# Spreading per-token norms over partitions by ScalarE copies and transposes instead of products with the identity

## The chip, the core and the metric

The kernel runs on one core of a Trainium2 chip. The metric is the device time of one execution in microseconds, lower is better. TensorE is called PE below, VectorE DVE, ScalarE ACT, GpSimd POOL and SyncE SP.

## What is computed

Two transformer blocks run one behind the other on 512 tokens of width 1024. The change lies in the second block, in its gated delta rule group and in the norm of both groups' outputs. Cut to that:

```python
def l2norm(x):
    return x * lax.rsqrt(jnp.sum(x * x, axis=-1, keepdims=True) + EPS)

def gated_deltanet_group(q, k, v, z, bb, aa, conv_w, a_log, dt_bias, out_gain):
    b, t, _ = q.shape
    qkv = jax.nn.silu(causal_depthwise_conv(jnp.concatenate([q, k, v], -1), conv_w))
    q, k, v = jnp.split(qkv, [DN_QK, 2 * DN_QK], axis=-1)
    q = l2norm(q.reshape(b, t, DN_HEADS, DN_HEAD_K).astype(jnp.float32)) * (DN_HEAD_K ** -0.5)
    k = l2norm(k.reshape(b, t, DN_HEADS, DN_HEAD_K).astype(jnp.float32))
...
    o = gated_delta_rule(q, k, v, g, beta)
...
    o = rmsnorm(o, out_gain) * jax.nn.silu(zf)
```

The second group is a differential attention whose output goes through the same kind of norm and gate. There are four heads of 128 in each group. x @ w_out_2 of both is added to the residual stream.

## The kernel before

Activations are stored transposed: a tile is 128 features (partitions) by 512 tokens (columns), one tile per head. Weights come as 131 units of 512 KB through a ring of four slots; SP loads each unit as RAW and POOL as HI, and DVE makes LO = RAW - HI, so that a product of f32 accuracy is three fast matmuls (`three`, L574) per 128x128 block. A unit gives one tile of 24 matmuls of 512 columns. A slot is loaded again when PE has released it (`unit_done`), and PE takes a unit when DVE has made its LO (`unit_split`).

Each engine has one instruction queue and runs it in order. For the second block all of them walk through one list, `MIX2_ORDER`, and each acts on those entries that concern it. A semaphore wait therefore holds back everything later on its engine. The entries that matter here:

- `kqv` t (t = 0 to 11): PE makes the product of a tile of delta keys (0 to 3), queries (4 to 7) or values (8 to 11). DVE evicts it to CB (L1470), ACT scales one tap out of it (L1276), DVE adds three taps (L1848), ACT applies silu (L1279) and, for keys and queries, the square (L1284).
- `x2`: DVE normalises two tiles of the residual stream X (L1857), and ACT sends them to memory (L1297, the spill).
- `l2s` t (`head_sums`): PE sums the squares over the partitions (L630), which leaves a number per token with the tokens on partitions. `l2r` (once for keys, once for queries): ACT takes the root (L1326), DVE the reciprocal (L1870), into L2C, 4 columns of 128 tokens per tile.
- `l2b` t (`spread_norm`): those numbers are needed along the columns, and alike on every partition. PE multiplies the column, broadcast to 128 columns, with the identity (`over_rows`, L636): four products of 128x128 f32 per tile. DVE multiplies the tile by the bank (L1873). Spreads 0 to 3 stand behind the products of tiles 8 to 11, spread 4 right behind spread 3, spreads 5 to 7 between quarters of the value product of the attention (`dfv`), with the decays of the delta rule (`decay`: DVE L1737, L1739, then ACT's exp L1352) beside them.
- `os`, `or`, `og` (`out_sums`, root and reciprocal L1925, `spread_out`): the same for the eight output tiles. 0 to 3 are the attention's, 4 to 7 the delta rule's. With `og` goes DVE's gain and gate (L1930) and its multiply by the bank (L1933). `oh` and `ol` split the result into a high part (ACT, L1424 or L1094) and a low part (DVE, L1938 or L1942) for the last product. `zs` is ACT's silu of four gate tiles (L1403).
- `w2`: the half of an output product that needs only the attention's outputs.

The banks of spreads alternate: 2 and 3 for the keys and queries, 3 and 4 for the outputs. The names in the rows are those of the buffers: the columns L2C and OC are part of SM.

Of the kernel before, what the change touches and what calls it, by code (L numbers as in the profile page):

```python
# [7 lines left out]
F32 = mybir.dt.float32  # L8
F32R = mybir.dt.float32r
ALU = mybir.AluOpType  # L10
ACT = mybir.ActivationFunctionType
# [3 lines left out]
P = 128  # L15
T = 512
D = 1024
KC = D // P
NB = T // P
# [268 lines left out]
def build(nc, x_t, wstream, params, consts, sgw_t, sgb, out_t):  # L288
    with ExitStack() as ctx:
        here = [16512]  # L290

        def place(name, shape, dt, at=None):

            size = 4 * int(np.prod(shape[1:]))
            if at is None:
                at = here[0]
                here[0] += (size + 31) // 32 * 32
            return nc.alloc_sbuf_tensor_at(name, shape, dt, offset=at)

        def sem(name):  # L300
            return ctx.enter_context(nc.semaphore(name))
# [17 lines left out]
        KB = 1024  # L319
# [38 lines left out]
        TR = arena + 48 * KB  # L358
# [10 lines left out]
        CB = place("CB", [P, 2, T + 4], F32, TR)  # L369
        R1 = place("R1", [P, T], F32, TR + 5 * KB)  # L370
        R2 = place("R2", [P, T], F32, TR + 7 * KB)
        BR = place("BR", [P, T], F32, TR + 11 * KB)
        SQ2 = place("SQ2", [P, 2, T], F32, TR + 13 * KB)
        ZT = place("ZT", [P, 8, T], F32, TR)
        SQO = place("SQO", [P, 2, T], F32, TR + 16 * KB)
        DQ = place("DQ", [P, 4, T], F32, arena + 72 * KB)
        DK = place("DK", [P, 4, T], F32, arena + 80 * KB)
        DV = place("DV", [P, NB, 512], F32, arena + 88 * KB)
# [13 lines left out]
        PS = [ctx.enter_context(nc.psum_tensor(f"bank{b}", [P, 512], F32)) for b in range(8)]  # L392
# [16 lines left out]
        L2C = SM[:, 200:232].rearrange("p (t b) -> p t b", b=NB)  # L409
        OC = SM[:, 232:264].rearrange("p (t b) -> p t b", b=NB)  # L410

        IDENT, ONES, HALF = (CON[:, c:c + P] for c in (K_ID, K_ONE, K_HALF))
# [7 lines left out]
        def par(c, n=1, p0=0, p1=P):  # L420
            return PAR[p0:p1, c:c + n]

        def heads(ap):
# [43 lines left out]
        cv_a, cv_v, cv_s = sem("cv_a"), sem("cv_v"), sem("cv_s")  # L467
        cols_mm, cols_made = sem("cols_mm"), sem("cols_made")
        dfv_freed = sem("dfv_freed")
        l2_sq, l2_mm, l2_rt, l2_rc, l2_bc, l2_made = (  # L470
            sem(n) for n in ("l2_sq", "l2_mm", "l2_rt", "l2_rc", "l2_bc", "l2_made"))
        qn_sq, qn_mm, qn_rt, qn_rc, qn_made = (sem(n) for n in ("qn_sq", "qn_mm", "qn_rt", "qn_rc", "qn_made"))
        tk_mm, tv_mm, g_mm, aq_mm = (sem(n) for n in ("tk_mm", "tv_mm", "g_mm", "aq_mm"))
        d_made, d_exp, eg_made, kd_made, vbt_made, nt_made, qe_made = (
# [6 lines left out]
        ds_mm, dmax, dexp, dw_made = (sem(n) for n in ("ds_mm", "dmax", "dexp", "dw_made"))  # L481
        dpt_mm, dpt_freed, dpv_mm, dpv_freed = (sem(n) for n in ("dpt_mm", "dpt_freed", "dpv_mm", "dpv_freed"))
        silu_z = sem("silu_z")
        o_sq, o_mm, o_rt, o_rc, o_bc, o_made = (sem(n) for n in ("o_sq", "o_mm", "o_rt", "o_rc", "o_bc", "o_made"))

        def bank_of(g):
            return PS[g % 2]
# [4 lines left out]
        def up_bank(g):  # L492
            return PS[g % 4]
# [7 lines left out]
        def out_tile(t):  # L501

            return (DQ, QT)[t // 4][:, t % 4, :]

# [62 lines left out]
        def _(pe):  # L567
            def three(out, w, x, k, first, last, flip=False):

                (wh, wl), (xh, xl) = w, x  # L570
                for n, (a, b) in enumerate(((wh, xh), (wh, xl), (wl, xh))):
                    if flip:
                        a, b = b, a
                    mm = pe.matmul(out, a, b, start=(first and n == 0), stop=(last and n == 2))  # L574
                return mm

            def ring(u, blk, n=P):
                s = u % RING
                return HI[:, s, n * blk:n * (blk + 1)], LO[:, s, n * blk:n * (blk + 1)]
# [46 lines left out]
            def token_sums(out, src, groups=ONES[:, 0:1]):  # L626

                n = groups.shape[1]
                for b in range(NB):
                    mm = pe.matmul(out[:, n * b:n * (b + 1)], src[:, P * b:P * (b + 1)], groups, start=True, stop=True)  # L630
                return mm

            def over_rows(out, column):

                for b in range(NB):
                    mm = pe.matmul(out[:, P * b:P * (b + 1)], column(b), IDENT, start=True, stop=True)  # L636
                return mm

            def sum_squares(n):
# [148 lines left out]
            with pe.Fori(1, NFF // 2) as i:  # L788
                for q in range(4):
# [3 lines left out]
                    for k in range(KC):  # L793
                        mm = three(up_bank(g)[:, :], ring(u, k), (GH[:, k, :], GL[:, k, :]), k, k == 0, k == KC - 1)
                    mm.then_inc(unit_done, 1)
            for m in range(KC):
                pe.wait_ge(gemm_freed, G_DN + m - (1 if m else 3))
                for c in range(NFF):
                    n = NFF * m + c
# [3 lines left out]
                    if m == 0:  # L803
                        pe.wait_ge(al_made, c + 1)
                    mm = three(bank_of(G_DN + m)[:, :], ring(u, n % 8), (AH[:, c, :], AL[:, c, :]), c,
                               c == 0, c == NFF - 1)
# [22 lines left out]
                token_sums(PS[5][:, NB * t:NB * (t + 1)], SQ2[:, t % 2, :]).then_inc(l2_mm, 1)  # L829

            def spread_norm(t):
                pe.wait_ge(l2_rc, t // 4 + 1)
                if t >= 2:
                    pe.wait_ge(l2_made, t - 1)
                else:
                    pe.wait_ge(lam_exp, 1)
                over_rows(PS[2 + t % 2], lambda b: L2C[:, t, b:b + 1].to_broadcast([P, P])).then_inc(l2_bc, 1)

            def qk_sums(n):
                pe.wait_ge(qn_sq, n + 1)  # L840
# [3 lines left out]
            def blk(b):  # L844
                return slice(P * b, P * (b + 1))
# [104 lines left out]
            def df_scores(n):  # L950
                h, i = n // NB, n % NB
                pe.wait_ge(qn_made, 8)
                for c in range(2):
                    if n:
                        pe.wait_ge(dexp, 2 * n + c - 1)
                    pe.matmul(PS[c][:, 0:P * (i + 1)], DQ[64 * c:64 * c + 64, h, blk(i)],  # L956
                              DK[64 * c:64 * c + 64, h, 0:P * (i + 1)], start=True, stop=True)\
# [21 lines left out]
            def out_sums(t):  # L979
# [3 lines left out]
                elif t >= 4:  # L983
                    pe.wait_ge(o_rt, 1)
                token_sums(PS[5][:, NB * t:NB * (t + 1)], SQO[:, t % 2, :]).then_inc(o_mm, 1)

            def spread_out(t):
                pe.wait_ge(o_rc, t // 4 + 1)
                if t >= 2:
                    pe.wait_ge(o_made, t - 1)  # L990
                over_rows(PS[3 + t % 2], lambda b: OC[:, t, b:b + 1].to_broadcast([P, P])).then_inc(o_bc, 1)

            for what, n in MIX2_ORDER:
                if what == "lam":
# [30 lines left out]
                elif what == "dfqk":  # L1025
                    n, part = n
# [30 lines left out]
                elif what == "z":  # L1057
                    n, part = n
# [14 lines left out]
        def _(act):  # L1073
# [68 lines left out]
            for what, n in MIX1_ORDER:  # L1142
# [15 lines left out]
                elif what == "A":  # L1158
                    w = P * (n % 4 + 1)
                    for e in range(2):  # L1160
                        c = (2 * n + e) % 16
# [5 lines left out]
                elif what == "N":  # L1167
                    w = P * (n % 4 + 1)
                    act.wait_ge(rc_made, n + 1)
                    for e in range(2):  # L1170
                        c = (2 * n + e) % 16
                        p = P1[:, 2 * (n % 2) + e, 0:w]
                        act.wait_ge(exp_made, 2 * n + e + 1)
                        act.activation(p, p, ACT.Copy, scale=RC1[:, c:c + 1]).then_inc(p_ready, 1)
                elif what == "B":
                    p, i = n // 4, n % 4
# [68 lines left out]
            def rows(stage):  # L1245

                if stage == 0:
                    act.activation(EA[0:4, :], par(C_ALOG, 1, 0, 4), ACT.Exp).then_inc(ba_a, 1)
                    act.wait_ge(ba_v, 1)
                    act.activation(R2[0:4, :], R1[0:4, :], ACT.Abs).then_inc(ba_a, 1)  # L1250
                    act.wait_ge(ba_a, 2)
                    act.activation(R2[0:4, :], R2[0:4, :], ACT.Exp, scale=-1.0).then_inc(ba_a, 1)
                    act.wait_ge(ba_a, 3)
                    act.activation(R2[0:4, :], R2[0:4, :], ACT.Ln, bias=EPSC[0:4, 3:4]).then_inc(ba_a, 1)
                else:
                    act.wait_ge(ba_v, 2)
                    act.activation(RS[32:36, :], BR[32:36, :], ACT.Exp, scale=-1.0).then_inc(ba_a, 1)
                    act.wait_ge(ba_v, 4)
# [9 lines left out]
            for what, n in MIX2_ORDER:  # L1268
# [48 lines left out]
                elif what == "dfv" and n == KC - 1:  # L1317
                    act.wait_ge(rcol_made, 3)
                    act.wait_ge(unit_done, U_DFV + 4)
                    for b, bank in enumerate((0, 1, 6, 7)):  # L1320
                        act.activation(DV[:, b, :], PS[bank][:, :], ACT.Copy, scale=RCOL[:, b:b + 1])\
                           .then_inc(dfv_freed, 1)
                elif what == "l2r":
                    act.wait_ge(l2_mm, 4 * n + 4)

# [4 lines left out]
                elif what == "dfqk":  # L1330
# [3 lines left out]
                    if part == 0:  # L1334
                        tile = (DQ if m % 2 == 0 else DK)[:, m // 2, :]
                        act.wait_ge(gemm_freed, G_DFQK + m + 1)
# [18 lines left out]
                elif what == "X":  # L1355
                    b, l = n
# [40 lines left out]
                elif what == "C":  # L1397
                    act.wait_ge(dpv_mm, n + 1)
                    act.activation(DQ[:, n, :], PS[7][:, :], ACT.Copy).then_inc(dpv_freed, 1)
                elif what == "zs":  # L1400
# [3 lines left out]
                elif what == "os":  # L1404
# [5 lines left out]
                    if n >= 2:  # L1410
                        act.wait_ge(o_mm, n - 1)
                    act.activation(SQO[:, n % 2, :], out_tile(n), ACT.Square).then_inc(o_sq, 1)
                elif what == "or":
# [17 lines left out]
        def _(dve):  # L1431
# [274 lines left out]
            def rows(stage):  # L1706

                if stage == 0:
                    dve.tensor_scalar(R1[0:4, :], BR[0:4, :], par(C_DTB, 1, 0, 4), None, ALU.add).then_inc(ba_v, 1)
                    dve.memset(RS[:, :], 0.0).then_inc(ba_v, 1)  # L1710
                else:
                    dve.wait_ge(ba_a, 4)
                    dve.wait_ge(ba_v, 2)
                    then(dve.tensor_scalar(R1[0:4, :], R1[0:4, :], 0.0, None, ALU.max))
                    then(dve.tensor_tensor(R1[0:4, :], R1[0:4, :], R2[0:4, :], ALU.add))
                    then(dve.tensor_scalar(R1[0:4, :], R1[0:4, :], EA[0:4, :], -1.0, ALU.mult, ALU.mult))
# [85 lines left out]
            def normalise_qk(m):  # L1802
                tile = (DQ if m % 2 == 0 else DK)[:, m // 2, :]
                dve.wait_ge(qn_rc, 2 * m + 2)
# [22 lines left out]
            for what, n in MIX2_ORDER:  # L1827
# [9 lines left out]
                elif what == "ba":  # L1837
                    dve.tensor_tensor(LP[0:64, :], par(C_LAM, 2, 0, 64), par(C_LAM + 2, 2, 0, 64), ALU.mult)\
                       .then_inc(lam_prod, 1)
                    evacuate(G_BA, U_BA, BR[0:36, :], 36)  # L1840
                    then(dve.memset(CB[:, :, 0:3], 0.0))
# [32 lines left out]
                elif what == "dfqk":  # L1874
# [7 lines left out]
                    if n < 8 and part == 3:  # L1882
                        evacuate(G_DFQK + n, U_DFQK + n, (DQ if n % 2 == 0 else DK)[:, n // 2, :])
                elif what == "decay":
# [178 lines left out]
```

## Time and profile before

| | us |
|---|---|
| median of 3 runs | 1018.99 |
| lowest, highest | 1017.77, 1021.33 |
| the profiled execution | 1021.21 |
| its span, first to last instruction | 1019.5 |
| PE busy in it | 963.6 |
| DVE busy | 591.0 |
| ACT busy | 303.7 |

The profile comes from one execution of its own. PE's matmuls overlap, so their busy time is modelled, and the times from the start of one to the start of the next are what a count should use. The granted clock of PE is given as a share of 2.4 GHz; it has two levels, 1.00 and 0.50, and is 0.97 on average here.

### The profile page before, as it was taken

How to read it: one execution, taken by the hardware profiler on the slowest of the kernel's cores; microseconds unless marked ns; L12 is line 12 of the kernel's file. 1: busy time of each engine (PE TensorE's matmuls, PEld its weight loads, DVE VectorE, ACT ScalarE, POOL GpSimd, SP SyncE). 2: the span in 40 equal slices, each digit the busy share in tenths (PEclk: the TensorE clock that was granted, in tenths of full speed). 3: DMA queues.
4: the chain of work that ended last, by engine and by line, in shares of the span. 5: the costliest groups of instructions: out<-in, count | busy, mean ns of one | idle time of the engine just before them, and what ended most of it. 6: DMA issues, size and time to landing. Idle time of an engine off the chain costs nothing.

```text
span 1019.5 us, 13491 instructions
## 1 busy us (share of the span) xinstructions
PE 963.6 (95%) x4650; PEld 778.2 (76%) x4650; DVE 591.0 (58%) x985; ACT 303.7 (30%) x557; POOL 72.5 (7%) x138
## 2 busy tenths in 40 slices
PE   9997998999999999999999999899959788999998
PEld 7886776787888888888888877788738656687887
DVE  6265346365867767775434436786477877334542
ACT  6143466323222222221101117432102335312310
POOL 0000000000110110110110100000000000000000
PEclk9998999999999999999999998999979968999999
DMA  8765331375556556656656543563433300033354
GB/s 277 228 196 188 124 118 49 103 227 165 188 185 203 192 185 199 196 184 196 195 181 202 189 153 128 170 218 123 136 92 108 109 1 1 10 114 104 104 167 164
DMA packets 49613, 154.83 MB, mean 152 GB/s; under 512 B 9488, under 2 KB 10512, under 8 KB 49312
## 3 DMA queue, kind: packets, MB, share of 16 engines
q1 hardware_dynamic: 22176, 75.70, 23.2%
q0 software_dynamic: 19008, 69.21, 20.6%
q10 hardware_dynamic: 8384, 9.29, 2.8%
q8 instruction: 31, 0.51, 0.2%
q14 instruction: 14, 0.11, 0.0%
HBM read 149.70 MB, written 4.49 MB: 151 GB/s over the span
## 4 chain that ended last, share of the span: by engine, by line
PE 75%; DVE 12%; DMA 5%; ACT 4%; issue 4%; ACTq 0%; DVEq 0%; POOLq 0%; SPq 0%
PE bank L574 63%; DMA HI<-wstream 4%; DVE LO L1478 2%; PE bank L630 1%; PE bank L956 1%; PE bank L636 1%; DVE QNR L1879 1%; PE bank L732 1%; PE bank L708 1%; PE bank L946 1%; PE bank L926 1%; PE bank L722 1%; DVE KT L1848 1%; PE bank L975 1%; DVE VT L1848 1%
## 5 line engine op out<-in xcount | busy, mean ns | idle before, releaser
L574 PE MATMUL bank<-GH,HI 128*128 128x512 f32 x720 | 296.0, 411 | 6.7 <-ACT QNR L1347 2.5
L574 PE MATMUL bank<-GL,HI 128*128 128x512 f32 x720 | 285.6, 397 | 0.0
L574 PE MATMUL bank<-GH,LO 128*128 128x512 f32 x720 | 285.5, 397 | 0.0
L1478 DVE TENSOR_TENSOR LO<-RAW,HI 128x1024 fp32r<-128x1024 f32 x88 | 107.5, 1221 | 153.2 <-DMA HI<-wstream 149.0
L574 PEld LDWEIGHTS bank<-GH,HI 128*128 128x128 f32 x720 | 138.6, 193 | 38.5 <-issue 3.9
L574 PEld LDWEIGHTS bank<-GH,LO 128*128 128x128 f32 x720 | 138.3, 192 | 30.5
L574 PEld LDWEIGHTS bank<-GL,HI 128*128 128x128 f32 x720 | 138.5, 192 | 27.6 <-issue 1.5
L556 POOL DMA_DIRECT2D HI<-wstream x132 | 69.9, 530 | 922.6 <-PE bank L574 911.4
L1206 ACT ACTIVATE YC<-AB,PAR 128x512 f32<-128x512 f32 x44 | 36.0, 818 | 140.7 <-DVE AB L1625 140.6
L574 PE MATMUL bank<-AH,HI 128*128 128x512 f32 x176 | 69.3, 394 | 0.0
L574 PE MATMUL bank<-AH,LO 128*128 128x512 f32 x176 | 69.0, 392 | 0.0
L574 PE MATMUL bank<-AL,HI 128*128 128x512 f32 x176 | 68.3, 388 | 0.0
L1625 DVE TENSOR_TENSOR AB<-bank,RB 128x512 f32<-128x512 f32 x44 | 30.4, 691 | 47.8 <-PE bank L574 47.8
L1619 DVE TENSOR_TENSOR LO<-RAW,HI 128x1024 fp32r<-128x1024 f32 x44 | 53.6, 1218 | 4.3 <-DMA HI<-wstream 4.2
L574 PE MATMUL bank<-HI,GH 128*128 128x512 f32 x96 | 38.4, 400 | 1.3 <-DVE LO L1485 0.8
L574 PEld LDWEIGHTS bank<-AH,LO 128*128 128x128 f32 x176 | 33.0, 188 | 7.7
L574 PEld LDWEIGHTS bank<-AL,HI 128*128 128x128 f32 x176 | 33.0, 188 | 7.4
L574 PEld LDWEIGHTS bank<-AH,HI 128*128 128x128 f32 x176 | 33.1, 188 | 6.6
L574 PE MATMUL bank<-LO,GH 128*128 128x512 f32 x96 | 37.5, 390 | 0.0
L574 PE MATMUL bank<-HI,GL 128*128 128x512 f32 x96 | 37.4, 390 | 0.0
L1094 ACT ACTIVATE GH<-X,SM 128x512 fp32r<-128x512 f32 x8 | 5.8, 724 | 104.1 <-DVE X L1683 104.1
L1636 DVE SCALAR_TENSOR_TENSOR YC<-AB,PAR,YC 128x512 f32<-128x512 f32 x44 | 33.1, 752 | 6.0 <-DVE YC L1632 0.3
(282 smaller groups left out, 1319.9 us busy)
## 6 DMA issues: line engine op xcount, KB each, us to landing
RAW<-wstream SPq DMA_DIRECT2D x135, 512.0 KB, 3.7
HI<-wstream POOLq DMA_DIRECT2D x132, 512.0 KB, 4.8
X<-x_t SPq DMA_DIRECT2D x8, 256.0 KB, 7.4
NCB<-out_t ACTq DMA_DIRECT2D x1, 2048.0 KB, 10.4
out_t<-X ACTq DMA_DIRECT2D x8, 256.0 KB, 2.2
XR<-out_t ACTq DMA_DIRECT2D x8, 256.0 KB, 2.9
out_t<-XR SPq DMA_DIRECT2D x8, 256.0 KB, 2.9
EG<-out_t ACTq DMA_DIRECT2D x1, 1024.0 KB, 4.5
```

The source lines that it names most:

```text
L556: pool.dma_start(HI[:, s, :], wstream[bass.ds(2 * i + s // 2, 1), :, 1024 * (s % 2):1024 * (s % 2 + 1)] .rearrange("o p n -> p (o n)")).th ...
L574: mm = pe.matmul(out, a, b, start=(first and n == 0), stop=(last and n == 2))
L630: mm = pe.matmul(out[:, n * b:n * (b + 1)], src[:, P * b:P * (b + 1)], groups, start=True, stop=True)
L636: mm = pe.matmul(out[:, P * b:P * (b + 1)], column(b), IDENT, start=True, stop=True)
L708: pe.matmul(PS[2 + e][:, 0:w], q[r, 4 + p, P * i:P * (i + 1)], k[r, p, 0:w], start=(part == 0), stop=False)
L722: mm = pe.transpose(PS[4 + e][:, P * j:P * (j + 1)], P1[:, 2 * (n % 2) + e, P * j:P * (j + 1)], IDENT)
L1206: act.activation(YC[:, gv, :], AB[:, gv, 2:T + 2], ACT.Identity, scale=PAR[:, bass.ds(6 * t + (C_FCW + 3 * gv + 2), 1)], bias=PAR[:, bass. ...
L1478: dve.tensor_tensor(LO[:, u % RING, :], RAW[:, u % RING, :], HI[:, u % RING, :].bitcast(F32), ALU.subtract).then_inc(unit_split, 1)
L1619: dve.tensor_tensor(LO[:, slot, :], RAW[:, slot, :], HI[:, slot, :].bitcast(F32), ALU.subtract).then_inc(unit_split, 1)
L1625: dve.tensor_tensor(AB[:, gv, 2:T + 2], up_bank(G_UP + 2 * tt + gv)[:, :], RB[:, :], ALU.mult)\
L1636: dve.scalar_tensor_tensor(YC[:, gv, :], AB[:, gv, 0:T], PAR[:, bass.ds(6 * t + (C_FCW + 3 * gv), 1)], YC[:, gv, :], ALU.mult, ALU.add).th ...
L1848: tap = dve.scalar_tensor_tensor(tile_of(n), CB[:, n % 2, j:T + j], par(C_DCW + 4 * n + j), tile_of(n), ALU.mult, ALU.add)
```

## The change

The product with the identity becomes two steps. ACT copies the four columns of a tile, each broadcast to 128, into a new buffer of 128x512 (L2W for the keys and queries, OW for the outputs, two of each), and PE transposes its four blocks of 128x128. PE waits for the copy (`l2_wide`, `o_wide`) instead of the reciprocal; the copy waits for the reciprocal, and from the third on for the transposes that read its buffer two copies ago. The buffers lie where R1 and R2, and the delta rule's VBT, are no longer used. The copies have no entries of their own: ACT acts on `l2b` and `og`, which it passed over before.

```diff
+        L2W = place("L2W", [P, 2, T], F32, TR + 5 * KB)
...
+        OW = place("OW", [P, 2, T], F32, TR + 20 * KB)
...
+            def turned_rows(out, wide):
+
+                for b in range(NB):
+                    mm = pe.transpose(out[:, P * b:P * (b + 1)], wide[:, P * b:P * (b + 1)], IDENT)
                 return mm
...
             def spread_norm(t):
-                pe.wait_ge(l2_rc, t // 4 + 1)
+                pe.wait_ge(l2_wide, t + 1)
                 if t >= 2:
                     pe.wait_ge(l2_made, t - 1)
                 else:
                     pe.wait_ge(lam_exp, 1)
-                over_rows(PS[2 + t % 2], lambda b: L2C[:, t, b:b + 1].to_broadcast([P, P])).then_inc(l2_bc, 1)
+                turned_rows(PS[2 + t % 2], L2W[:, t % 2, :]).then_inc(l2_bc, 1)
...
             def spread_out(t):
-                pe.wait_ge(o_rc, t // 4 + 1)
+                pe.wait_ge(o_wide, t + 1)
                 if t >= 2:
                     pe.wait_ge(o_made, t - 1)
-                over_rows(PS[3 + t % 2], lambda b: OC[:, t, b:b + 1].to_broadcast([P, P])).then_inc(o_bc, 1)
+                turned_rows(PS[3 + t % 2], OW[:, t % 2, :]).then_inc(o_bc, 1)
...
+                elif what == "l2b":
+                    act.wait_ge(l2_rc, n // 4 + 1)
+                    if n >= 2:
+                        act.wait_ge(l2_bc, n - 1)
+                    act.activation(L2W[:, n % 2, :].rearrange("p (b c) -> p b c", b=NB),
+                                   L2C[:, n, :].unsqueeze(2).to_broadcast([P, NB, P]), ACT.Copy).then_inc(l2_wide, 1)
+                elif what == "og":
+                    act.wait_ge(o_rc, n // 4 + 1)
+                    if n >= 2:
+                        act.wait_ge(o_bc, n - 1)
+                    act.activation(OW[:, n % 2, :].rearrange("p (b c) -> p b c", b=NB),
+                                   OC[:, n, :].unsqueeze(2).to_broadcast([P, NB, P]), ACT.Copy).then_inc(o_wide, 1)
```

On PE, at the end of the product of value tile 8 (bank is the tile's PSUM bank, SQ the squares, CON the constants with the identity, SM the small columns), there stood before:

```order
L574 MATMUL bank<-GL,HI 128x512
L574 MATMUL bank<-GH,LO 128x512
L630 MATMUL bank<-CON,SQ_101 128x1 [waits l2_sq]
L630 MATMUL bank<-CON,SQ_101 128x1 x3
L636 MATMUL bank<-CON,SM 128x128 [waits lam_exp,l2_rc]
```

and now:

```order
L576 MATMUL bank<-GL,HI 128x512
L576 MATMUL bank<-GH,LO 128x512
L632 MATMUL bank<-CON,SQ_102 128x1 [waits l2_sq]
L632 MATMUL bank<-CON,SQ_102 128x1 x3
L644 MATMUL bank<-CON,L2W 128x128 [waits lam_exp,l2_wide]
```

Nothing moved on PE; what the spread waits for is another semaphore. On ACT, from the work on value tile 8 (scaled tap, silu, spill of X) to that on tile 9, before:

```order
L1276 ACTIVATE VT<-CB,PAR 128x512 [waits gemm_freed]
L1279 ACTIVATE VT<-VT 128x512 [waits cv_v]
L1297 DMA out_t<-X 128x512 [waits x_updated] x2
L1276 ACTIVATE VT<-CB,PAR 128x512 [waits gemm_freed]
L1279 ACTIVATE VT<-VT 128x512 [waits cv_v]
```

and now:

```order
L1284 ACTIVATE VT<-CB,PAR 128x512 [waits gemm_freed]
L1287 ACTIVATE VT<-VT 128x512 [waits cv_v]
L1305 DMA out_t<-X 128x512 [waits x_updated] x2
L1335 ACTIVATE L2W<-SM 128x512 [waits l2_rc]
L1284 ACTIVATE VT<-CB,PAR 128x512 [waits gemm_freed]
L1287 ACTIVATE VT<-VT 128x512 [waits cv_v]
```

The copy for spread 0 is put behind the spill of tile 8's step. On ACT, from the silu of the last four gate tiles ZT to the splits of outputs 4 to 7, before:

```order
L1403 ACTIVATE ZT<-ZT 128x512 [waits gemm_freed] x4
L1094 ACTIVATE GH<-QT 128x512 [waits unit_done,o_made]
L1428 DMA XR<-out_t 128x512
L1094 ACTIVATE GH<-QT 128x512 [waits unit_done,o_made]
L1428 DMA XR<-out_t 128x512
L1094 ACTIVATE GH<-QT 128x512 [waits unit_done,o_made]
```

and now:

```order
L1423 ACTIVATE ZT<-ZT 128x512 [waits gemm_freed] x4
L1341 ACTIVATE OW<-SM 128x512 [waits o_bc,o_rc] x2
L1102 ACTIVATE GH<-QT 128x512 [waits unit_done,o_made]
L1448 DMA XR<-out_t 128x512
L1102 ACTIVATE GH<-QT 128x512 [waits unit_done,o_made]
L1448 DMA XR<-out_t 128x512
L1341 ACTIVATE OW<-SM 128x512 [waits o_bc,o_rc]
L1102 ACTIVATE GH<-QT 128x512 [waits unit_done,o_made]
```

The copies for outputs 4 and 5 stand behind the silus, the one for output 6 behind the splits of outputs 4 and 5.

## Rows read from the trace of the kernel before

**Rows 1.** The page, part 1: busy us, share of the span, instructions.

```profile
PE 963.6 (95%) x4650; PEld 778.2 (76%) x4650; DVE 591.0 (58%) x985; ACT 303.7 (30%) x557; POOL 72.5 (7%) x138
```

**Rows 2.** Timeline of PE, 665 to 701: start, us, engine, line, operation, idle before.

```profile
665.75 0.95 PE L630 MATMUL bank<-CON,SQ 128*128 128x1 f32 x8
666.55 1.14 PE L636 MATMUL bank<-CON,SM 128*128 128x128 f32 x8
667.45 0.48 PE L574 MATMUL bank<-GH,HI 128*128 128x512 f32 x1
...
673.00 0.95 PE L630 MATMUL bank<-CON,SQ 128*128 128x1 f32 x8
...
689.22 0.50 PE L574 MATMUL bank<-HI,GH 128*128 128x512 f32 x1 [0.52 <-DVE CB L1470]
...
693.10 1.13 PE L636 MATMUL bank<-CON,SM 128*128 128x128 f32 x8 [0.86 <-DVE KT L1873]
...
700.46 1.05 PE L636 MATMUL bank<-CON,SM 128*128 128x128 f32 x8
```

**Rows 3.** Timeline of ACT and its DMA queue, 670 to 701.

```profile
670.53 1.00 ACTq L1297 DMA_DIRECT2D out_t<-X  x2
...
677.77 1.00 ACTq L1297 DMA_DIRECT2D out_t<-X  x2
...
692.38 0.63 ACT L1279 ACTIVATE VT<-VT 128x512 f32<-128x512 f32 x1 [2.46 <-DVE VT L1848]
...
699.95 0.63 ACT L1352 ACTIVATE AQK<-AQK 128x512 f32<-128x512 f32 x1 [3.01 <-DVE AQK L1739]
```

**Rows 4.** Timeline of DVE: the evictions of value tiles 8, 9 and 11.

```profile
665.98 0.68 DVE L1470 TENSOR_TENSOR CB<-bank,RB 128x512 f32<-128x512 f32 x1
...
673.20 0.69 DVE L1470 TENSOR_TENSOR CB<-bank,RB 128x512 f32<-128x512 f32 x1
...
688.48 0.68 DVE L1470 TENSOR_TENSOR CB<-bank,RB 128x512 f32<-128x512 f32 x1
```

**Rows 5.** Timeline of PE, 729 to 731: four f32 transposes, and what follows.

```profile
729.87 0.60 PE L875 MATMUL bank<-CON,VT 128*128 128x128 f32 x4
730.23 0.48 PE L574 MATMUL bank<-GH,HI 128*128 128x512 f32 x1
```

**Rows 6.** Stretches: us, busy of each engine, granted clock of PE, DMA, GB/s.

```profile
651.00:656.00 5.00, 4.62 (x17) 3.89 (x18) 3.74 (x6) 2.24 (x3) 0.00 (x0) 0.66 0.21 70
745.00:752.00 7.00, 6.76 (x14) 4.33 (x14) 5.99 (x28) 0.08 (x1) 0.00 (x0) 0.55 0.00 0
90.30:98.00 7.70, 7.61 (x27) 6.18 (x28) 1.88 (x7) 2.59 (x11) 0.28 (x1) 0.64 0.00 0
```

**Rows 7.** Timeline of PE: the idles ahead of those three stretches.

```profile
651.38 1.03 PE L630 MATMUL bank<-CON,SQ 128*128 128x1 f32 x8 [3.52 <-ACT SM L1326]
...
745.13 2.07 PE L842 MATMUL bank<-SQD,CON 128*128 128x512 f32 x2 [4.71 <-ACT SQD L1341]
...
90.39 0.93 PE L708 MATMUL bank<-KH,MH 64*128 64x256 f32 x2 [5.31 <-ACT P L1165]
```

**Rows 8.** Timeline around output spreads 0, 4 and 6: PE, ACT and DVE.

```profile
926.17 0.63 ACT L1403 ACTIVATE ZT<-ZT 128x512 f32<-128x512 f32 x1 [5.05 <-DVE ZT L1470]
926.48 1.16 PE L636 MATMUL bank<-CON,SM 128*128 128x128 f32 x8 [1.07 <-DVE SM L1925]
...
968.63 0.63 ACT L1403 ACTIVATE ZT<-ZT 128x512 f32<-128x512 f32 x1 [0.30 <-DVE ZT L1470]
970.42 1.95 PE L636 MATMUL bank<-CON,SM 128*128 128x128 f32 x16
973.35 1.23 DVE L1478 TENSOR_TENSOR LO<-RAW,HI 128x1024 fp32r<-128x1024 f32 x1 [4.75 <-DMA HI<-wstream]
976.11 1.13 PE L636 MATMUL bank<-CON,SM 128*128 128x128 f32 x8 [0.98 <-DVE QT L1933]
977.38 0.63 ACT L1094 ACTIVATE GH<-QT 128x512 fp32r<-128x512 f32 x1 [0.76 <-DVE QT L1933]
```

More of the change, by code:

```diff
@@ L469, in build @@
         dfv_freed = sem("dfv_freed")
-        l2_sq, l2_mm, l2_rt, l2_rc, l2_bc, l2_made = (
-            sem(n) for n in ("l2_sq", "l2_mm", "l2_rt", "l2_rc", "l2_bc", "l2_made"))
+        l2_sq, l2_mm, l2_rt, l2_rc, l2_wide, l2_bc, l2_made = (
+            sem(n) for n in ("l2_sq", "l2_mm", "l2_rt", "l2_rc", "l2_wide", "l2_bc", "l2_made"))
         qn_sq, qn_mm, qn_rt, qn_rc, qn_made = (sem(n) for n in ("qn_sq", "qn_mm", "qn_rt", "qn_rc", "qn_made"))
@@ L483, in build @@
         silu_z = sem("silu_z")
-        o_sq, o_mm, o_rt, o_rc, o_bc, o_made = (sem(n) for n in ("o_sq", "o_mm", "o_rt", "o_rc", "o_bc", "o_made"))
+        o_sq, o_mm, o_rt, o_rc, o_wide, o_bc, o_made = (sem(n) for n in ("o_sq", "o_mm", "o_rt", "o_rc", "o_wide", "o_bc", "o_made"))
         def bank_of(g):
@@ L636, in over_rows @@
                     mm = pe.matmul(out[:, P * b:P * (b + 1)], column(b), IDENT, start=True, stop=True)
+                return mm
+            def turned_rows(out, wide):
+                for b in range(NB):
+                    mm = pe.transpose(out[:, P * b:P * (b + 1)], wide[:, P * b:P * (b + 1)], IDENT)
                 return mm
```

## The prediction

> **What bounds the kernel now.** I read the busy shares first: PE is busy 95% of the span and its matmul instructions lie almost end to end [rows 1], so a microsecond taken off PE's queue is worth a microsecond only where PE isn't waiting, and a microsecond of new waiting costs all of it. Then I read PE's order of time around the eight norm spreads of the delta keys and queries. One tile's product is 24 matmuls from 667.45 to 673.00, 5.55 us, and the spread ahead of it takes from 666.55 to 667.45, 0.90 us; between the product of tile 8 and that of tile 9 PE has nothing but eight sum instructions and the spread, with no wait [rows 2]. The first stage ends for this count where the value products of the second attention begin, at 689.22. Last I read what ScalarE does at the same time: it stands behind PE. The eviction of tile 8 starts on VectorE at 665.98 [rows 4], and ScalarE comes to the end of what that eviction sets off (scaled copy, three taps on VectorE, silu, two spill DMAs) only at 671.53 [rows 3]. That 5.5 us lag is what the change makes PE wait for.
>
> **The arithmetic of a spread.** Now four products, seen as eight instructions, take 0.90 us. Four transposes of 128x128 f32 take 0.36 us to the next matmul (729.87 to 730.23) [rows 5]. I take 0.45 us saved per spread and not the full 0.54, since the 0.90 holds some of the change-over from the sums; 16 x 0.45 = 7.2 us on PE in all if nothing waits. The Trainium skill (TensorE: Matmul & The Clock Gate, Terms) calls transpose mode 4 times as fast for FP32; the rows here show about twice, and by its factor the sum below would be some 3 us lower. A new copy on ScalarE reads a column of 4 numbers broadcast to 512. No row shows that source; the nearest is an SBUF to SBUF pass of 128x512, 0.63 us (the silu at 692.38) [rows 3]; at least half of it, 0.3 us, at most 0.8 (a pass of VectorE with a PSUM source, 0.69 [rows 4], and a start). I take 0.65 with its hand-over. No table load comes with it.
>
> **Where the copy stands.** In ScalarE's order the copy for spread 0 is behind the silu and the two spill DMAs of tile 8; in PE's order spread 0 is directly behind the product of tile 8. Before, the spread needed only l2_rc, long there. So PE now waits, with its whole queue behind it (the next product), for ScalarE's work on the tile it has just finished. From the start of the eviction to the end of the new copy:
> tile 8: 671.53 - 665.98 + 0.65 = 6.2 us; tile 9: the two spill DMAs start at 677.77 and take 1.00, eviction at 673.20, so 678.77 - 673.20 + 0.65 = 6.2 us; tile 11, with no spill: silu 692.38 + 0.63, eviction 688.48, so 4.5 + 0.65 = 5.2 us; tile 10, with one spill DMA, is taken as 5.6 us [rows 3, 4].
> After a wait nothing runs ahead, so the four add up one behind another. Spread 0 starts at 665.98 + 6.2 = 672.2. Then each turn is spread 0.4 + product 5.5 + lag: 0.4 + 5.5 + 6.2 = 12.1, 0.4 + 5.5 + 5.6 = 11.5, 0.4 + 5.5 + 5.2 = 11.1. Spread 3 starts at 706.9; spread 4 follows at its copy's end, 0.65 later, and takes 0.4: the value products begin at 707.95 and not at 689.22 [rows 2]: **+18.7 us**. VectorE's last wait there (0.89 us until the eviction of tile 11) is inside this.
> Spreads 5 to 7 lie between quarters of the value products. The 0.86 us wait for VectorE before spread 5 [rows 2] goes, since its tile is long made, and three spreads save 1.35. But the copies for 6 and 7 stand behind the exponentials of the decays on ScalarE; one runs at 699.95 for 0.63 while PE wants spread 7 at 700.46 [rows 3, 2], so the copy ends about 0.8 us after PE is ready, twice: +1.6. Net **-0.6 us**.
>
> **The clock.** Four times PE now idles for about 5.5 us. The granted clock after such idles: behind 3.52 us of idle, 5 us at 0.66; behind 4.71 us, 7 us at 0.55; behind 5.31 us, 7.7 us at 0.64 [rows 6, 7]. Lost is length x (1 - clock): 1.7, 3.15, 2.8 us; mean 2.55. I charge 2.6 for each: 4 x 2.6 = **+10.4 us** (bounds 6.8 and 12.6). PE thus pays for the wait twice, once idle and once at half clock (1.2 GHz).
>
> **The output norms.** Spread 0 of the outputs waited 1.07 us for the reciprocal and starts at 926.48; the silu of the last z tile starts at 926.17 and takes 0.63 [rows 8]; the copy behind it ends at 927.45, so +1.0 us, less the faster spread: +0.5. Spreads 1 to 3 have at least a quarter product and a scan step between them (over 4 us) against a multiply, a split copy and the new copy (about 2.8 us): hidden, saved 3 x 0.4. So PE comes to the tail 0.7 us early. Cover gone, each would cost what the copy lacks, under 1 us. In the tail the copies for 4 and 5 are in time: silu from 968.63 + 0.63 + 2 x 0.65 = 970.6, PE is there at 970.42 [rows 8]. The copy for 6 is put behind both splits of outputs 4 and 5: the second starts at 977.38 and takes 0.63, + 0.65 = 978.7; PE took spread 6 at 976.11. VectorE's chain there hangs on the landing of a weight unit (LO at 973.35 [rows 8]), which PE's 0.7 us lead moves along, so 978.0: +1.9, less 0.5 for the spread and 0.4 for spread 7, = +1.0 us against before. The idle ahead of it grows from 0.98 us [rows 8] to about 4.7, so the clock falls once more: +2.6. Together **+3.6 us**. Behind it come only PE's products, so it stays.
>
> **Sum.** 18.7 - 0.6 + 10.4 + 3.6 = 32.1 us. The profiled execution has a span of 1019.5 us and took 1021.21; it would take 1053.3. That execution is 2.2 us over the median of the three runs, 1018.99; on the median I say **1051.1 us**, 3.1% slower. Later stages wait for chains that themselves start from PE's products (the spill, the gather, the substitution), so they move with it and give nothing back.
>
> **Rivals.**
> 1. The clock stays low across the turns. For it: the new idles are longer than any of the three rows shows, and come again in every turn. Then products 9 to 11 take twice their 5.5 us (16.5 more), the spreads and sums add 2, the first value quarters 5: 23.5 and not 10.4, and the tail 2.5 more. 1051.1 + 15.6 = 1066.7 us. Against it: after each of the three idles the full clock was back within 4 to 7 us [rows 6]. The Trainium skill (TensorE: Matmul & The Clock Gate, HAM oscillation) describes a loop whose waits make every round start cold; by that, the loss comes every round, as I charge, and it bears on this change by speaking against it. Chance 0.12.
> 2. The clock costs next to nothing, because idle and burst fall otherwise: 1018.99 + 18.1 + 1.0 = 1038 us. Against it all three rows. Chance 0.08.
> 3. The delay is soaked up: weight units land while PE idles, and a later place that hangs on a landing (LO at 973.35) starts sooner. The ring holds four units, so at most about 5 us in each of two places: 1041 us. Against it: each landing is set off by PE's own release of a slot. Chance 0.08.
> 4. The other side: ScalarE is in time. Then all 16 spreads save 0.45 us and the time is 1018.99 - 7.2 = 1011.8 us. It decides at the first four spreads, by whether the copy ends within the 0.80 us of sums (665.75 to 666.55) after the product; the rows put it at 6.2 us. It needs ScalarE to be a tile ahead. Chance 0.03.
> 5. The spreads aren't moved behind the silu in fact, only the copy's own 0.65 us is added, 8 x 0.65 less 7.2: 1017 us, no change. It contradicts the order of instructions. Chance 0.02.
> Forecast: 0.67.
>
> **Chances and range.** 1040 to 1064 us takes in the forecast with its bounds (clock 6.8 to 12.6, a copy of 0.3 or 0.8 us on six exposed places, under 2 us either way), the third rival and part of the first. A measurement of this kernel tells about 0.3%, 3 us, from no change. Faster 0.03, same 0.02, slower 0.95.
>
> **What would show it.** PE's first four 128x128 transposes on L2W each wait for the new copy, 5 to 6 us, by the waits of PE; the granted clock of that stage falls from near 1.00 to about 0.8; the value products begin some 27 us later (18.7 and three of the four clock losses); before the spread of output 6 PE waits over 4 us for the OW copy; a group of four transposes takes 0.36 to 0.44 us; the copies take 0.6 us. I am wrong if those waits are under 2 us, or if a later wait has shrunk by as much as these grew.

## The result, and the profile after

| | before | changed |
|---|---|---|
| median, us | 1018.38 (4 runs, 1015.54 to 1021.33) | 1049.16 (4 runs, 1047.63 to 1050.33) |
| profiled execution, its span | 1021.21, 1019.5 | 1047.63, 1046.0 |
| mean granted clock in it | 0.970 | 0.949 |

The ratio is 1.0301, with a 95% interval from 1.0267 to 1.0335: 3.0% slower. The forecast was 1051.1 us, with a range from 1040 to 1064. Single executions of one kernel here lie about 1% apart, so I read causes from stages of the traces and not from the difference of two medians. The profiled execution is the slowest of the four of the kernel before and the fastest of the four of the changed one, so that their spans differ by 26.5 us only.

The page of the changed kernel, part 1, answers to [rows 1]: PE has 64 instructions fewer and 4.9 us more of modelled busy time, a sign that some of it ran slower; ACT has 16 more and 9 us more.

```profile
PE 968.5 (93%) x4586; PEld 779.2 (74%) x4586; DVE 591.7 (57%) x985; ACT 312.8 (30%) x573; POOL 72.4 (7%) x138
```

The timeline of PE from the end of tile 8's product to the decays answers to [rows 2] (start, us, engine, line, operation, idle before and who ended it):

```profile
664.21 0.95 PE L632 MATMUL bank<-CON,SQ 128*128 128x1 f32 x8
670.73 1.11 PE L644 MATMUL bank<-CON,L2W 128*128 128x128 f32 x4 [5.58 <-ACT L2W L1335]
671.50 0.78 PE L576 MATMUL bank<-GH,HI 128*128 128x512 f32 x1
...
678.84 0.95 PE L632 MATMUL bank<-CON,SQ 128*128 128x1 f32 x8
685.34 1.12 PE L644 MATMUL bank<-CON,L2W 128*128 128x128 f32 x4 [5.55 <-ACT L2W L1335]
...
698.93 1.12 PE L644 MATMUL bank<-CON,L2W 128*128 128x128 f32 x4 [5.73 <-ACT L2W L1335]
...
711.96 1.97 PE L644 MATMUL bank<-CON,L2W 128*128 128x128 f32 x8 [5.15 <-ACT L2W L1335]
713.58 0.78 PE L576 MATMUL bank<-HI,GH 128*128 128x512 f32 x1
...
717.71 0.60 PE L644 MATMUL bank<-CON,L2W 128*128 128x128 f32 x4
718.06 0.48 PE L576 MATMUL bank<-HI,GH 128*128 128x512 f32 x1
...
721.60 0.66 PE L644 MATMUL bank<-CON,L2W 128*128 128x128 f32 x4 [0.52 <-ACT L2W L1335]
...
725.54 0.66 PE L644 MATMUL bank<-CON,L2W 128*128 128x128 f32 x4 [0.52 <-ACT L2W L1335]
```

Where the next product followed 1.70 us behind the end of tile 8's (665.75 to 667.45, [rows 2]), there are now four waits of 5.15 to 5.73 us, 22.0 us in all, each ended by a copy. Four transposes take 0.35 us (717.71 to 718.06), but 0.77 us behind a wait (670.73 to 671.50), where the clock is low. The product behind the first wait takes 7.34 us (671.50 to 678.84) and not 5.55.

ACT's timeline in the same place answers to [rows 3]. The copy takes 0.63 us and starts where the spill's second DMA is issued, 5.6 us behind the eviction. Of these, 1.07 us are ACT's wait for DVE's second update of X, which that DMA needs and the copy doesn't:

```profile
668.35 0.63 ACT L1287 ACTIVATE VT<-VT 128x512 f32<-128x512 f32 x1 [2.46 <-DVE VT L1868]
669.01 1.00 ACTq L1305 DMA_DIRECT2D out_t<-X  x2
670.05 0.63 ACT L1335 ACTIVATE L2W<-SM 128x512 f32<-128x512 f32 x1 [1.07 <-DVE X L1877]
```

with DVE's eviction of tile 8, which answers to [rows 4]:

```profile
664.45 0.68 DVE L1490 TENSOR_TENSOR CB<-bank,RB 128x512 f32<-128x512 f32 x1
```

The stretches view (us, busy of PE, PEld, DVE, ACT, POOL, granted clock, DMA share, GB/s) shows the clock of the stage and of 6 us behind the wait at output spread 6. Both stood at 1.00 before:

```profile
664.00:714.00 50.00, 28.00 (x111) 23.08 (x110) 22.48 (x32) 11.98 (x18) 2.11 (x4) 0.75 0.36 118
1000.00:1006.00 6.00, 5.08 (x14) 4.21 (x15) 2.90 (x5) 2.01 (x4) 0.00 (x0) 0.50 0.38 116
```

The timeline of the outputs, PE, ACT and DVE, answers to [rows 8]: a longer wait at spread 0, the two copies for 4 and 5 in time, and the wait for copy 6, which comes behind the split at 999.71. That wait stands under the copy, as it came last. But spread 6 also needs DVE's multiply of output 4 (997.61 to 998.30), so some 1.8 of the 4.25 us would have been there with the copy in time.

```profile
950.33 0.66 PE L644 MATMUL bank<-CON,OW 128*128 128x128 f32 x4 [1.97 <-ACT OW L1341]
...
991.64 1.13 ACT L1341 ACTIVATE OW<-SM 128x512 f32<-128x512 f32 x2
992.90 1.04 PE L644 MATMUL bank<-CON,OW 128*128 128x128 f32 x8
997.61 0.69 DVE L1953 TENSOR_TENSOR QT<-QT,bank 128x512 f32<-128x512 f32 x1
999.71 0.63 ACT L1102 ACTIVATE GH<-QT 128x512 fp32r<-128x512 f32 x1 [0.75 <-DVE QT L1953]
1000.25 0.61 ACT L1341 ACTIVATE OW<-SM 128x512 f32<-128x512 f32 x1
1000.91 1.11 PE L644 MATMUL bank<-CON,OW 128*128 128x128 f32 x4 [4.25 <-ACT OW L1341]
```

Cut at the same instructions of PE, the stages of all profiled executions are as follows. A runs from the end of value tile 8's product to the start of the attention's value products, B from there to the delta rule's first block products, C from there to the end of gate tile 3's product, D from there to the first matmul behind output spread 7, E is the rest to the end. Before: 665.75, 689.22, 704.11, 925.24, 980.65, 1019.5. Changed: 664.21, 713.58, 728.79, 948.20, 1007.09, 1046.0.

| us | A | B | C | D | E | clock kept in A |
|---|---|---|---|---|---|---|
| before | 23.47 | 14.89 | 221.13 | 55.41 | 38.85 | yes |
| changed | 49.37 | 15.21 | 219.41 | 58.89 | 38.91 | no |
| e1, keys and queries alone | 48.49 | 15.13 | 219.54 | 55.21 | 38.91 | no |
| e2, outputs alone | 24.13 | 14.90 | 221.81 | 59.39 | 38.85 | yes |
| e3, copies early | 23.34 | 14.01 | 219.28 | 53.23 | 38.90 | yes |
| e4, copies early, products | 23.48 | 15.42 | 220.14 | 56.74 | 38.84 | yes |
| e5, the wait alone | 50.34 | 14.54 | 219.64 | 55.01 | 38.88 | no |
| e6, changed, waits filled | 43.97 | 13.94 | 219.10 | 59.30 | 38.87 | yes |
| e7, copies ahead of the spill | 48.47 | 15.59 | 217.01 | 59.47 | 38.87 | no |
| e8, tail's copies early | 49.86 | 15.16 | 219.70 | 55.44 | 38.92 | no |
| e9, direct transposes | 23.63 | 13.47 | 219.87 | 55.00 | 38.87 | yes |
| e10, as e7, waits filled | 40.11 | 13.94 | 219.63 | 57.06 | 38.91 | yes |

The change adds 25.9 us in A, 0.3 in B and 3.5 in D. What it doesn't touch, ahead of A and in C, is 1.5 and 1.7 us shorter in this execution; C varies from 217.0 to 221.8 us over these twelve.

### The profile page after: what moved, and what is told of

Same layout as the page of the kernel before. It is cut to its first block, busy times and chain, and to the rows that moved or that the text cites. A ratio compares the mean times of both kernels' runs of the same rounds, so it can differ in the third digit from the quotient of the medians.

```text
span 1046.0 us, 13391 instructions
## 1 busy us (share of the span) xinstructions
PE 968.5 (93%) x4586; PEld 779.2 (74%) x4586; DVE 591.7 (57%) x985; ACT 312.8 (30%) x573; POOL 72.4 (7%) x138
## 4 chain that ended last, share of the span: by engine, by line
PE 74%; DVE 12%; DMA 5%; ACT 4%; issue 4%; ACTq 1%; POOLq 0%; DVEq 0%; SPq 0%
PE bank L576 61%; DMA HI<-wstream 4%; DVE LO L1498 1%; PE bank L740 1%; PE bank L632 1%; PE bank L964 1%; PE bank L644 1%; DVE QNR L1899 1%; PE bank L716 1%; DVE VT L1868 1%; PE bank L730 1%; PE bank L954 1%; PE bank L934 1%; DVE KT L1868 1%; PE bank L983 1%
```

## The experiments

Each ratio is to executions of the kernel before that were taken beside the run. Their medians are 1018.6 us for e1 to e4, 1016.1 for e5 to e8 and 1017.1 for e9 and e10, so between these groups the ratios are to be compared, and not the medians.

### Which spreads cost it: e1 and e2

e1 leaves the output spreads as they were, e2 those of the keys and queries. The core of e1:

```diff
-                pe.wait_ge(o_wide, t + 1)
+                pe.wait_ge(o_rc, t // 4 + 1)
...
-                turned_rows(PS[3 + t % 2], OW[:, t % 2, :]).then_inc(o_bc, 1)
+                over_rows(PS[3 + t % 2], lambda b: OC[:, t, b:b + 1].to_broadcast([P, P])).then_inc(o_bc, 1)
```

> Only the eight spreads of the delta keys and queries go by ScalarE copies and transposes; the output norms stay products with the identity. Theory (PE waits four times for a copy that stands behind ScalarE's work on the tile PE has just finished, idle plus half clock): the first stage alone costs 26.2 us in the trace of the changed kernel, so about 1018.4 + 26 = 1044.5 us, and the four waits of 5.2 to 5.7 us are all there. Rival (a general slowing, or the output norms carry much of it): under 1038 us.

> Only the eight spreads of the outputs go by copies and transposes. Theory: +0.5 us at spread 0, -0.4 each at spreads 1 to 3, +1.0 us and one clock loss of about 2 us at spread 6: about +3 us, 1021.5 us, with one PE wait of over 4 us. Rival (the clock loss isn't taken, or the tail hides it): 1018.4 or below.

e1: 1043.52 us, ratio to before 1.0249 (1.0217 to 1.0281). e2: 1021.29 us, 1.0030 (1.0009 to 1.0051). The parts add up: 24.9 + 2.7 = 27.6 us against 30.8 measured for the whole, within the scatter; the stages do so better, A with e1 and D with e2. PE's timeline in e2 has one long wait for a copy, at the tail, and the clock fell behind it, as the stretch below says:

```profile
981.04 0.74 PE L644 MATMUL bank<-CON,OW 128*128 128x128 f32 x4 [4.39 <-ACT OW L1335]
```

```profile
979.00:987.00 8.00, 5.96 (x23) 4.92 (x24) 4.39 (x8) 2.39 (x5) 0.00 (x0) 0.79 0.31 99
```

### The wait or the new instructions: e5

The kernel before, with no copy and no transpose, in which PE only waits as long as ACT's silu of the tile takes:

```diff
                 pe.wait_ge(l2_rc, t // 4 + 1)
+                if t < 4:
+                    pe.wait_ge(cv_s, t + 9)
```

> The kernel before, no copies and no transposes, but spreads 0 to 3 of the keys also wait for the silu of value tiles 8 to 11. Theory (the wait is the cost): lag 4.5 us per tile, each turn 0.9 + 5.5 + 4.55 us, the value products begin some 16 us later, and four clock losses of about 1.6 us: 1018.4 + 22 = 1040 us. Rival (the copies or transposes themselves cost it): 1018.4 us.

1045.46 us, 1.0270 (1.0232 to 1.0308). A wait with no copy behind it makes a cost as large as that of the change; stage A takes 50.34 us against 49.37. I expected 1040. The 1.6 us that I had charged per turn for the clock is what the product behind a wait loses (7.1 to 7.2 us, against 5.55). But the four products of a spread ran at half clock too and took 1.70 us (674.13 to 675.83) and not 0.81 to 0.90, five times. That the two totals come out so close is in part luck: the waits here are shorter (4.88, 3.89, 4.67 and 4.68 us, 18.1 in all, against 22.0), and the five spreads take 4.6 us more than transposes do at half clock.

```profile
674.13 2.05 PE L636 MATMUL bank<-CON,SM 128*128 128x128 f32 x8 [4.88 <-issue]
675.83 0.77 PE L574 MATMUL bank<-GH,HI 128*128 128x512 f32 x1
...
683.02 0.95 PE L630 MATMUL bank<-CON,SQ 128*128 128x1 f32 x8
687.86 2.05 PE L636 MATMUL bank<-CON,SM 128*128 128x128 f32 x8 [3.89 <-issue]
```

The wait stands under "issue" here, as the profile names no releaser for it: such a row has to be read with the code beside it.

### The price of the clock: e6

The changed kernel with spare matmuls into a bank that nobody reads, so that PE is busy while it waits. Nothing else differs.

```diff
             def spread_norm(t):
+                if t < 4:
+                    pe.wait_ge(rb_ready, 3)
+                    for _ in range(22):
+                        pe.matmul(PS[7][:, :], GH[:, 0, 0:P], GH[:, 0, :], start=True, stop=True)
                 pe.wait_ge(l2_wide, t + 1)
```

> The changed kernel with 22 spare matmuls of 128x512 (5.0 us, into a bank that nobody reads) ahead of each of key spreads 0 to 3, so that PE is busy while it waits for the copy; nothing is due later by them. Theory (PE pays twice, idle and then at half clock): the stage runs at a granted clock of 1.00 and the product behind each spread takes 5.5 us and not 7.0 to 7.3; 7 to 8 us are saved: 1041.5 us. Rival (the clock costs nothing): 1049 us or more. The rival that the clock stays low through all turns would have given over 10 us back.

1040.81 us, 1.0229 (1.0189 to 1.0269), against 1.0301 for the changed kernel: some 7 us less, with more work on PE. The two intervals just touch, so the stages have to decide. The stretch stands at full clock:

```profile
660.00:715.00 55.00, 52.29 (x252) 42.71 (x251) 29.32 (x40) 15.10 (x21) 2.64 (x5) 1.00 0.39 129
```

```profile
667.13 5.24 PE L843 MATMUL bank<-GH 128*128 128x512 f32 x22
...
673.73 0.66 PE L644 MATMUL bank<-CON,L2W 128*128 128x128 f32 x4 [1.36 <-ACT L2W L1339]
674.14 0.48 PE L576 MATMUL bank<-GH,HI 128*128 128x512 f32 x1
```

The filler held up no spread: each time it ended before the copy, for which PE still waited 1.36, 0.45, 0.74 and 0.17 us. Stages A and B together are 57.91 us with the filler and 64.58 without, so 6.7 us of the change's 26.2 us there are the clock's. The true share is about a microsecond more: in this execution tile 8's eviction began a microsecond late, because LO waited for a weight unit.

```profile
666.30 1.23 DVE L1502 TENSOR_TENSOR LO<-RAW,HI 128x1024 fp32r<-128x1024 f32 x1 [0.92 <-DMA HI<-wstream]
667.44 0.68 DVE L1494 TENSOR_TENSOR CB<-bank,RB 128x512 f32<-128x512 f32 x1
```

### A shorter lag: e7 and e10

The copies for spreads 0 to 2 stand ahead of the spill DMAs on ACT (a function `widen` holds the copy):

```diff
                 elif what == "x2":
+                    if n >= 1:
+                        widen(n - 1)
```

> The changed kernel with the copies for spreads 0 to 2 ahead of the spill DMAs of X on ScalarE, behind the silu as before. Theory (each microsecond of lag is a microsecond of the end): the lag falls by 1.07, 1.07 and 0.47 us, so 2.6 us less: 1046.5 us. Rival (VectorE's or another wait is next in line at once): 1049 us.

1047.73 us, 1.0318 (1.0287 to 1.0350), against 1.0301 for the changed kernel: no gain that can be seen, and 0.9 us in stage A where 2.6 were expected. The waits did shrink:

```profile
671.10 1.12 PE L644 MATMUL bank<-CON,L2W 128*128 128x128 f32 x4 [4.36 <-ACT L2W L1280]
671.87 0.78 PE L576 MATMUL bank<-GH,HI 128*128 128x512 f32 x1
...
679.76 0.95 PE L632 MATMUL bank<-CON,SQ 128*128 128x1 f32 x8
685.07 1.11 PE L644 MATMUL bank<-CON,L2W 128*128 128x128 f32 x4 [4.36 <-ACT L2W L1280]
```

The four waits are 4.36, 4.36, 5.15 and 5.15 us, 19.0 and not 22.0. But the product behind the first now takes 7.89 us (671.87 to 679.76), and the three take 23.3 us where they took 21.2 in the changed kernel. So 3.0 us of idle went and 2.1 us of half clock came. Whether that is so in every execution isn't shown; e10 asks what the shorter lag is worth with the clock held up, by 17 spare matmuls ahead of each of the four:

> The changed kernel with the copies for spreads 0 to 2 ahead of the spill DMAs, and 17 spare matmuls (3.9 us) ahead of spreads 0 to 3. Theory (without them the shorter waits gave 3.0 us of idle back, of which longer spells at half clock took 2.1): with the clock kept up, the whole 2.6 us of lag is gained against the run with 22 spare matmuls, the stage up to the value products is 44.0 - 2.6 = 41.4 us. Rival (something else is next in line): 43 us or more.

1036.05 us, 1.0183 (1.0144 to 1.0223). Stage A is 40.11 us against 43.97 in e6; less the microsecond by which e6 was late, that is 2.9 to 3.0 us, where 2.6 were expected. In the stage a microsecond of lag is a microsecond of time, as long as the clock doesn't move. The intervals of the two runs overlap, so the whole time doesn't tell them apart for certain.

### The tail: e8

The copies for outputs 6 and 7 stand ahead of the splits of outputs 4 and 5:

```diff
                 elif what == "oh":
+                    if n in (4, 5):
+                        widen_out(n + 2)
                     act.wait_ge(o_made, n + 1)
```

> The changed kernel with the copies for outputs 6 and 7 ahead of the splits of outputs 4 and 5. Theory: the 4.2 us wait at output spread 6 falls to about 1.5 us (VectorE's o_made), no clock loss there: 4 us less, 1045 us. Rival (the wait for the weight unit in VectorE's chain decides, not the copy): 1048 us or more.

1042.53 us, 1.0260 (1.0229 to 1.0292): D is 55.44 us and not 58.89, 3.5 us less, and the clock stood at 1.00 from 1000 to 1006 us. What is left of the wait is DVE's, for output 4, of which 0.98 us was there before [rows 8]:

```profile
1001.40 0.63 PE L644 MATMUL bank<-CON,OW 128*128 128x128 f32 x4 [2.31 <-DVE QT L1958]
```

### The copies where they hurt nobody: e3 and e4

Every copy earlier on ACT: those for 0 to 4 ahead of the work on the tile just finished, 5 and 6 ahead of the exponentials and 7 behind the first of them, those of the outputs ahead of the last silu and of the splits. e4 is the same, but PE multiplies the wide columns with the identity and doesn't transpose them.

```diff
                 elif what == "kqv":
+                    if n >= 8:
+                        widen(n - 8)
+                    if n == 11:
+                        widen(4)
                     act.wait_ge(gemm_freed, G_KQV + n + 1)
...
                     for t in range(4 * n, 4 * n + 4):
+                        if t in (3, 7):
+                            widen_out(t - 3)
+                            widen_out(t - 2)
                         act.wait_ge(gemm_freed, G_Z + t + 1)
...
                 elif what == "oh":
+                    if n in (0, 1, 4, 5):
+                        widen_out(n + 2)
```

> The whole change, but each copy stands earlier in ScalarE's order: ahead of the convolution step of tiles 8 to 11, ahead of the exponentials, ahead of the last silu of each four, and ahead of the splits. Theory (the cost is only where the copies stand): no wait for L2W over 1 us; PE saves up to 0.45 us in 16 spreads, less some 2.7 us for spreads 0 to 5, where VectorE's evictions come late anyway, and 0.6 us lost at output spread 0: about 1014.5 us. Rival (copies and transposes cost more in themselves than the products): at or over 1018.4 us.

> As the run with the early copies, but PE multiplies the widened columns with the identity (eight instructions) and doesn't transpose them (four). It measures the price of the transposes alone. Theory: 0.45 us more per spread, of which those behind a late VectorE show nothing: 3 to 7 us over the early copies, so 1018 to 1021 us. Rival (transposes are no cheaper in place): equal to the early copies.

e3: 1016.43 us, 0.9988 (0.9965 to 1.0012). e4: 1019.48 us, 1.0005 (0.9986 to 1.0024). The position was the whole cost: the same copies and transposes, elsewhere in the queue, take 33 us less than the changed kernel. Against the kernel before nothing can be told. What the transposes themselves gain shows between e3 and e4: 3.5 us in D and 1.4 us in B, and nothing in A. The medians differ by 3.1 us, with intervals that overlap.

In A of e3 PE waited 1.38 us for the copy of spread 2, where I had expected no such wait over 1 us. That copy stood on ACT behind the root for the queries and its table load (678.56 to 680.03). Behind it came waits for DVE, and at output spread 0 a wait of 1.73 us for a copy, against 1.07 for the reciprocal before. The copies aren't what keeps A from getting shorter, though: e9, which has none, takes 23.63 us there, with waits of 1.99 and 1.02 us for DVE. The waits of e3:

```profile
680.70 0.66 PE L644 MATMUL bank<-CON,L2W 128*128 128x128 f32 x4 [1.38 <-ACT L2W L1280]
...
687.09 1.18 PE L644 MATMUL bank<-CON,L2W 128*128 128x128 f32 x8 [0.24 <-ACT L2W L1280]
688.98 0.50 PE L576 MATMUL bank<-HI,GH 128*128 128x512 f32 x1 [0.72 <-DVE CB L1506]
...
693.35 0.66 PE L644 MATMUL bank<-CON,L2W 128*128 128x128 f32 x4 [1.35 <-DVE QT L1909]
```

### No copies at all: e9

If a product can read the broadcast column as its stationary side, so can a transpose. The kernel before with one line changed:

```diff
                 for b in range(NB):
-                    mm = pe.matmul(out[:, P * b:P * (b + 1)], column(b), IDENT, start=True, stop=True)
+                    mm = pe.transpose(out[:, P * b:P * (b + 1)], column(b), IDENT)
```

> The kernel before with the products of over_rows turned into transposes that read the broadcast column itself: no copy, no new wait, the four spreads of the other norms too. Theory (the transposes' gain is real where PE sets the pace, and the copies were never needed for it): output stage 55.4 - 3 us, quarters of the value products 14.9 - 0.9 us, no gain up to the value products, where VectorE is late; 1018 - 4 = 1014 us. Rival (a transpose of a broadcast source is slower, or the gain ends in other waits): 1018 us.

1013.33 us, 0.9965 (0.9940 to 0.9989): faster than both kernels, by 0.35% against the one before, and about what was expected. The profiled execution took 1018.41 us and is slower than most of the twelve. All 20 groups of four take one instruction each where they took two; the source line's view says so (L636 x80, it was x160):

```profile
L636 PE MATMUL bank<-CON,SM x80: 270/272/322, 52.2 to 977.8; 128*128 128x128 f32 x80
```

Stage B is 13.47 us, 1.4 less. D is 55.00, hardly less: the wait at output spread 6 grew to 2.63 us, since PE comes there sooner and DVE doesn't, and in this execution the clock fell behind it. e3, with a wait of 1.87 us there, kept it and has 53.23.

```profile
972.68 0.62 PE L636 MATMUL bank<-CON,SM 128*128 128x128 f32 x4 [2.63 <-DVE QT L1933]
```

```profile
972.00:978.00 6.00, 5.32 (x21) 4.31 (x22) 5.10 (x8) 1.90 (x3) 0.00 (x0) 0.72 0.48 132
```

## Why the prediction was right, and where its terms were off

- **The mechanism.** PE waits for a copy that stands on ACT behind the work on the tile that PE has just finished. e5 shows that the wait makes the cost without the copies, e3 that the copies make none without the wait.
- **The lag.** Forecast 6.2, 6.2, 5.6 and 5.2 us from eviction to the copy's end; the first is 664.45 to 670.68, 6.2 us, and the others, from DVE's evictions at 679.04, 693.24 and 706.85, are 6.2, 5.6 and 5.1. Stage A grew by 25.9 us. Of these, the three products behind a wait took 4.7 us more than 5.5 each, and the five groups of transposes at half clock some 1.9 more than the forecast's 0.4 each. That leaves 19.3 us for the 22.0 us of waits, less what the spreads and the wait for DVE took before; the term was 18.7.
- **The clock, over-sized.** The term was 4 x 2.6 = 10.4 us. Measured in the trace: 4.7 for three products, 1.9 for the transposes, and 1.3 for the first value quarter (713.58 to 717.71, 4.13 us, against 2.86 before): 7.9 us. e6 gives 6.7, or some 7.7 with the late eviction set right. The three rows were too few to average: the four waits cost 2.0 us each, 1.4 to 1.8 of it in the product behind, which is nearer to the lowest row (1.7) than to the mean (2.55). In the traces of e1 and e8, which have the same code here, the product lost 1.1 to 1.6 us.
- **Spreads 5 to 7.** Forecast -0.6 us; stage B is +0.3, of which the clock made 1.3, so -1.0. The two waits behind the exponentials are there, 0.52 us each and not 0.8.
- **The outputs.** Forecast +3.6, measured +3.5 us. The wait at spread 6 is 4.25 us, forecast 4.7, with the clock at 0.50 behind it. From the start of spread 6 to the end of spread 7 it is 6.18 us, against 3.58 at full clock in e8, so the clock took 2.6 us, as charged. That it did so is in part luck: the same stretch takes 5.21 us in e2, 6.22 in e6, 5.16 in e7 and 4.89 in e10, a loss of 1.3 to 2.6.
- **The sum.** The terms gave 32.1 us; the touched stages have 29.7, the medians 30.8. The 2.4 us between the terms and the stages are the clock's term, which was 2.5 too large. The 1.9 us between the forecast and the median are less than its interval (some 3.4 us either way) and can't be put down to one term.
- **The signs.** They came, but for two sizes: the granted clock fell to 0.75 and not 0.8, and the groups of transposes behind a wait took 0.77 us, outside the forecast's 0.36 to 0.44, which holds at full clock (0.35).
- **Rivals.** The one with the clock low through all turns falls: the mean in A is 0.75, and the three products take 6.9 to 7.3 us and not 11. That the clock costs nothing falls with e6. Soaked-up delay falls too: E is 38.9 us in all, and C shows no gain that e1 and e3 don't also have, one with the delay and one without. ACT in time, the rival on the other side, is what e3 builds by moving the copies; it gives 1016.4 and not 1011.8. All of the gain in A is missing, where DVE is late (e9 has as little of it with no copies); how the rest divides isn't shown.
- The Trainium skill (TensorE: Matmul & The Clock Gate, HAM oscillation) tells of a loop in which each wait is paid again in a cold start. The turns here do that: they wait some 5.5 us, then lose 1.4 to 1.8 us in the product. The figure for transposes in the Trainium skill (TensorE: Matmul & The Clock Gate, Terms), 4 times as fast for FP32, doesn't hold for this use: 0.81 us for four products against 0.35 us for four transposes at full clock, 2.3 times.

## What to carry to other kernels

A cheaper instruction on the busiest engine is paid for by where its input is made: look up what stands ahead of the producer in its own queue, and count the lag from the event that the consumer has just caused, not from when the data could be ready. If that lag can't be hidden, the cost is the wait and a spell at half clock behind it; moving the producer up in its queue took all of it away here. And before adding a step that prepares an operand, try whether the cheaper instruction reads the old operand as it is.

## What the runs showed that I had not expected

- A shorter wait gave nothing back in e7: the waits lost 3.0 us, and the products behind them took 2.1 us more at half clock. Only with PE kept busy (e10 against e6) did the shorter lag come out whole. One execution of each was profiled, so how often it goes that way stays open.
- The clock also fell behind a wait of 2.63 us (e9, tail: 0.72 over 6 us) but not behind 1.97 us (output spread 0 of the changed kernel) or 2.31 us (output spread 6 of e8). The idle's length alone doesn't settle it: the loss behind 4.36 us (2.3 us, in e7) was larger than behind 5.55 us (1.4 us).
- Spare matmuls sped the changed kernel up by some 7 us, though no result depends on them.
